# Layer 1 attention with stationary value heads and early normalisation, in a hybrid retention and attention trunk on eight cores

### Which function is being tuned?

```python
def swa_mixer(h, positions, w_qkv, b_qkv, w_out, q_gain, k_gain, sinks):
    g = SWA_Q_HEADS // SWA_KV_HEADS                       # 16 // 4
    proj = h @ w_qkv + b_qkv
    q, k, v = jnp.split(proj, cuts, axis=-1)
    q = rope(rmsnorm(to_heads(q, SWA_Q_HEADS), q_gain), positions, ROPE_DIMS, ROPE_THETA)
    k = rope(rmsnorm(to_heads(k, SWA_KV_HEADS), k_gain), positions, ROPE_DIMS, ROPE_THETA)
    v = to_heads(v, SWA_KV_HEADS)
    ...
    o, _ = banded_attn(q, k, v, SWA_WINDOW - 1, sinks.reshape(SWA_KV_HEADS, g))
    return from_heads(o).astype(h.dtype) @ w_out

# in banded_attn
    p = jnp.exp(s - m)
    den = jnp.sum(p, axis=-1, keepdims=True) + jnp.exp(sk - m)
    o = jnp.einsum('bhgnqk,bhnkd->bhgnqd', p, vb) / den

# in reference
    for layer in range(DEPTH):
        x = x + mixer(rmsnorm(x, norm_mix[layer]), ...)
        h = rmsnorm(x, norm_mlp[layer])
        x = x + jnp.square(jax.nn.relu(h @ mlp_w_up[layer])) @ mlp_w_down[layer]
```

### What was edited?

Layer 1 attention: the values lose their column of ones (`V1` is 64 wide per head). `Exp` sums the probabilities itself (`accum_out`); VectorE adds the sink, takes the reciprocal and scales the whole of `Z` (128 x 1024) before it is transposed. `values1` has the values of a head stationary and writes the transposed result directly, so `turn_out1` and `o1n` go. The orders of the three engines there are new. OB0, the first chunk of the output projection, gets a place of its own in the memory of staging buffers 6 and 7, which is used for it from layer 0's MLP on; it is split one step of the MLP after Q1. Six staging buffers are then in turn, until the load of UB2a, where 6 and 7 come back. GpSimd takes its part of W_lo (768 of 2048 columns) also for Q3, OB0 to OB3, UB0a to UB1b, and for KV0 and KV1 as before.

Layer 0's MLP: its first product begins with four steps on token tile 0 alone, and its last accumulation goes over all four sums with the first chunk before the second.

```diff
-    return (2, 3, 7, 0, 4, 5, 1, 6)[(r - LATE) % RAWS]
+    if r < LAST:
+        return SIX[(r - LATE) % 6]                         # SIX = (2, 3, 0, 1, 4, 5)
+    return ((6, 7) + SIX[(LAST - LATE) % 6:] + SIX[:(LAST - LATE) % 6])[(r - LAST) % RAWS]

-ALONE = ["EV0", ..., "UA2"] + W_NAMES[WI["Q2"]:]
+ALONE = ["EV0", ..., "UA2", "Q2"] + W_NAMES[WI["DB0a"]:]

 def values1(g):
     pe.wait_ge(zT_copied, g + 1)
     ...
-    for n in range(4):
-        for k in range(2):
-            at = 512 * k + 256 * (n % 2) + P * (n // 2)
-            last = mm(ps[:, 6 + g % 2, (HD + 1) * n:(HD + 1) * (n + 1)], PT_1[:, g % 2, at:at + P], V1[:, k, g, :],
+    for k in range(2):
+        for e in range(2):
+            at = 512 * k + 256 * e
+            last = mm(ps[HD * e:HD * (e + 1), 6 + g % 2, 0:256], V1[:, k, g, :], PT_1[:, g % 2, at:at + 256],
                       start=k == 0, stop=k == 1)
     last.then_inc(zv_done, 1)
-
-def turn_out1(g):
-    pe.wait_ge(o_normed, g + 1)
-    for c in range(2):
-        last = nc.tensor.transpose(ps[:, 6 + g % 2, P * c:P * (c + 1)], o1n[:, g % 2, P * c:P * (c + 1)], ident)
-    last.then_inc(oT_done, 1)

 def turn_probs1(g):
-    pe.wait_ge(z_exp, g + 1)
+    pe.wait_ge(z_ready, g + 1)

 # ScalarE
-    last = A(Z[g % 3][:, c], Z[g % 3][:, c], ACT.Exp, scale=nrh1[:, h:h + 1], bias=negm[:, h:h + 1])
+    last = A(Z[g % 3][:, c], Z[g % 3][:, c], ACT.Exp, scale=nrh1[:, h:h + 1], bias=negm[:, h:h + 1],
+             accum_out=den[:, h:h + 1])

 # VectorE, normalise1
-    dve.wait_ge(zv_done, g + 1)
-    o = ps[:, 6 + g % 2, 0:4 * (HD + 1)].rearrange("p (h d) -> p h d", h=4)
-    step.did(E.tensor_tensor(den[:, c]..., o[:, :, HD:HD + 1], es[:, c]..., ALU.add))
+    step.did(E.tensor_tensor(den[:, c], den[:, c], es[:, c], ALU.add))
     step.did(E.reciprocal(rden[:, c], den[:, c]))
-    E.tensor_tensor(o1n[:, g % 2, :]..., o[:, :, 0:HD], over(rden[:, c], 4), ALU.mult).then_inc(o_normed, 1)
+    E.tensor_tensor(z, z, rden[:, c]....to_broadcast([P, 4, 256]), ALU.mult).then_inc(z_ready, 1)

 # TensorE, the order in layer 1
-            turn_probs1(0)
-            project1(("Q", 2), ("Q2", "Q3"), 1, True, ks=range(4, 7))
+            project1(("Q", 2), ("Q2", "Q3"), 1, True, ks=range(4, 8))
+            turn_probs1(0)
+            turn_queries1(2)
             values1(0)
-            project1(("Q", 2), ("Q2", "Q3"), 1, True, ks=range(7, 8))
             turn_probs1(1)
-            turn_queries1(2)
-            turn_out1(0)
             scores1(2)
             values1(1)
...
 # layer 0's MLP, first product: tile 0 first
+                    pe.wait_ge(nT_lo, 2)
+                    for d in range(KD // 2):
+                        up_tile(d, 0)
...
+                    if (j, f) == (0, 0) and d < KD // 2:
+                        up_tile(d, 1)
+                        continue
...
 # layer 0's MLP, last sums
             finished(("DA%d" % j, "DA%d" % (j + 1)), lambda k, i: hidden0(j + k // 2, k % 2, i), (1, 0), 0,
-                     lambda: pe.wait_ge(a_lo, j + 2), both_turns(2, (1, 0)))
+                     lambda: pe.wait_ge(a_lo, j + 2), last_turns, by_chunk=True)
```

More of the change, by code:

```diff
@@ L47 @@
            + [n for j in range(N0 + 1) for n in (["UA%d" % j] if j < N0 else []) + (["DA%d" % (j - 1)] if j else [])
-              + (["Q0"] if j == EARLY + 2 else ["Q1"] if j == EARLY + 3 else [])]
+              + (["Q0"] if j == EARLY + 2 else ["Q1"] if j == EARLY + 3 else ["OB0"] if j == EARLY + 4 else [])]
            + ["KV0", "KV1", "Q2", "Q3"]
-           + ["OB%d" % c for c in range(4)]
+           + ["OB%d" % c for c in range(1, 4)]
            + [n for j in range(N1 + 1) for n in (["UB%da" % j, "UB%db" % j] if j < N1 else [])
@@ L60, in slot_of @@
         return W_SLOTS + int(n[1])
-    return (w - 2 * (w >= WI["EV0"]) - (w > WI["Q0"]) - (w > WI["Q1"])) % W_SLOTS
+    if n == "OB0":
+        return W_SLOTS + 2
+    return (w - 2 * (w >= WI["EV0"]) - (w > WI["Q0"]) - (w > WI["Q1"]) - (w > WI["OB0"])) % W_SLOTS
 W_AT = [slot_of(w) for w in range(len(W_NAMES))]
@@ L72 @@
 RAWS = 8
+LAST = RI["UB2a"]
+SIX = (2, 3, 0, 1, 4, 5)
 def raw_of(r):
@@ L114 @@
 OUT_PIECES = [(0, 512), (512, 768), (768, 1024)]
-ALONE = ["EV0", "EV1", "OA0", "OA1", "OA2", "OA3", "UA0", "UA1", "DA0", "UA2"] + W_NAMES[WI["Q2"]:]
+ALONE = ["EV0", "EV1", "OA0", "OA1", "OA2", "OA3", "UA0", "UA1", "DA0", "UA2", "Q2"] + W_NAMES[WI["DB0a"]:]
 POOL_TURN = [sum(n not in ALONE for n in W_NAMES[:w + 1]) for w in range(len(W_NAMES))]
+LAST_67 = [n for r, n in enumerate(STREAM) if r < LATE and RAW_AT[r] in (6, 7)][-1]
 def lo_cut(name):
@@ L180, in build_program @@
         raw01 = new("raw01", [P, 2, CHUNK])
+        raw67_at = here()
         raw67 = new("raw67", [P, 2, CHUNK])
@@ L212, in build_program @@
         W_hi_of = [W_hi[:, s, :] for s in range(W_SLOTS)] + [place("W_hi4", g_at, [P, CHUNK], f32r)[:, :],
-                                                            place("W_hi5", lo_at + 6144, [P, CHUNK], f32r)[:, :]]
+                                                            place("W_hi5", lo_at + 6144, [P, CHUNK], f32r)[:, :],
+                                                            place("W_hi6", raw67_at, [P, CHUNK], f32r)[:, :]]
         W_lo_of = [W_lo[:, s, :] for s in range(W_SLOTS)] + [place("W_lo4", pt_at, [P, CHUNK], f32r)[:, :],
-                                                            place("W_lo5", lo_at + 14336, [P, CHUNK], f32r)[:, :]]
+                                                            place("W_lo5", lo_at + 14336, [P, CHUNK], f32r)[:, :],
+                                                            place("W_lo6", raw67_at + 8192, [P, CHUNK], f32r)[:, :]]
         raw23 = place("raw23", v_at, [P, 2, CHUNK])
@@ L287, in build_program @@
         Gk = place("Gk", lo_at + 28672, [P, OWN, 256])
-        o1n = place("o1n", lo_at + 30720, [P, 2, 256])
-        V1 = place("V1", x_at, [P, OWN, KVH, HD + 1])
+        V1 = place("V1", x_at, [P, OWN, KVH, HD])
         Gq = place("Gq", lo_at + 6144, [P, D])
@@ L360, in build_program @@
             sem(n) for n in ("b_added", "kb_added", "l1_sq", "k1_ready", "q1_ready", "t1_done", "t1_copied")]
-        o_normed, oT_done = sem("o_normed"), sem("oT_done")
+        z_ready = sem("z_ready")
         sq_read = sem("sq_read")
@@ L439, in _ @@
                     sp.wait_ge(pv_done, OWN * 2)
+                if r in (LAST, LAST + 1):
+                    sp.wait_ge(*CHUNK_USED["OB0"])
                 if r in (LATE + 4, LATE + 5):
@@ L745, in sums_of, with finished @@
                 return last
-            def finished(names, lhs, tiles, bank, ready=lambda: None, turns=lambda n, k: None):
+            def finished(names, lhs, tiles, bank, ready=lambda: None, turns=lambda n, k: None, by_chunk=False):
                 sums = [(i, c) for i in tiles for c in range(2)]
                 order = [(n, k) for n in range(len(sums)) for k in range(4)]
-                if len(sums) > 2:
+                if by_chunk:
+                    order = [(n, k) for h in ((0, 1), (2, 3)) for n in range(len(sums)) for k in h]
+                elif len(sums) > 2:
                     order = [(n, k) for h in ((0, 1), (2, 3)) for n in range(2) for k in h] + order[8:]
@@ L818, in _, with up_tile @@
             finished(("OA2", "OA3"), lambda k, i: mixed(4 + k, i), (0, 1), 0, turns=attended)
+            def up_tile(d, i):
+                hi, lo = pair("UA0", P * d, P * d + P)
+                r = slice(P * i, P * (i + 1))
+                o = ps[:, 4, :].rearrange("p (l n) -> p l n", l=2)[:, :, r]
+                if d == 0:
+                    mm(o, hi, H_both[:, d, :, r], start=i == 0, stop=False, skip_group_check=True)
+                mm(o[:, 0, :], lo, H_hi[:, d, r], start=False, stop=False, skip_group_check=True)
+                if d > 0:
+                    mm(o, hi, H_both[:, d, :, r], start=False, stop=d == KD - 1, skip_group_check=True)
             def up0(j):
@@ L834, in up0 @@
                             pe.wait_ge(nT_lo, 3 + d // 4)
+                    if (j, f) == (0, 0) and d < KD // 2:
+                        up_tile(d, 1)
+                        continue
+                    if (j, f, d) == (0, 0, KD - 1):
+                        up_tile(d, 0)
+                        up_tile(d, 1)
+                        continue
                     w = 1024 * f + P * d
@@ L841, in up0 @@
                     else:
-                        mm(o[:, 0:2 * P], lo, H_hi[:, d, :], start=False, stop=False)
-                        last = mm(o, hi, H_both[:, d, :, :], start=False, stop=d == KD - 1)
+                        mm(o[:, 0:2 * P], lo, H_hi[:, d, :], start=False, stop=False, skip_group_check=(j, f) == (0, 0))
+                        last = mm(o, hi, H_both[:, d, :, :], start=False, stop=d == KD - 1, skip_group_check=(j, f) == (0, 0))
                 last.then_inc(u_done, 1)
@@ L862, in _, with last_turns @@
             pe.wait_ge(a_lo, j + 1)
+            def last_turns(n, k):
```

(96 more changed lines are left out.)

2 lines of the change are left out of this document (1 added, 1 removed).

### What does the profiler show before the change?

One profiled execution on the slowest core, in us unless ns is written; L12 is line 12 of the kernel. 1 busy time (PEld: TensorE's weight loads), 2 busy tenths in 40 slices (PEclk: granted clock), 3 DMA queues, 4 the chain that ended last, 5 costly groups with the idle time before them and its releaser, 6 DMA issues.

```text
span 586.3 us, 8558 instructions; the slowest of 8 cores (585.1 to 586.3 us)
## 1 busy us (share of the span) xinstructions
PE 562.5 (96%) x3416; PEld 472.2 (81%) x3416; DVE 402.7 (69%) x612; ACT 316.7 (54%) x380; POOL 182.4 (31%) x98
## 2 busy tenths in 40 slices
PE   0999999999999999999999999999999999999997
PEld 0989899888887678878888888888788686888885
DVE  6568835737965755487864455874487888988986
ACT  5694746231535567246453545463553776877762
POOL 2402996022442000003675466766422100000000
PEclk9999999999999999999999999999999999999999
DMA  8997554531062403599856546786523447999960
GB/s 257 335 324 238 187 172 150 182 110 35 7 209 72 146 2 108 171 313 336 291 209 221 207 146 215 259 244 215 216 72 108 145 136 238 302 345 335 339 241 36
DMA packets 17174, 115.42 MB, mean 197 GB/s; under 512 B 2032, under 2 KB 2544, under 8 KB 3696
## 3 DMA queue, kind: packets, MB, share of 16 engines
q1 hardware_dynamic: 15696, 108.98, 55.8%
q10 hardware_dynamic: 1440, 5.90, 3.4%
HBM read 114.35 MB, written 0.52 MB: 196 GB/s over the span
## 4 chain that ended last, share of the span: by engine, by line
PE 90%; DMA 4%; DVE 3%; ACT 2%; issue 1%; POOL 1%; DVEq 0%; SPq 0%; ACTq 0%; POOLq 0%
PE ps L464 22%; PE ps L466 21%; PE ps L465 21%; PE ps L843 9%; PE ps L842 5%; DMA raw<-xs_in 3%; PE ps L716 2%; PE ps L689 1%; PE ps L701 1%; PE ps L839 1%; DMA raw<-w_in 1%; PE ps L923 1%; PE ps L523 1%; DVE W_lo L1454 1%; PE ps L772 1%
## 5 line engine op out<-in xcount | busy, mean ns | idle before, releaser
L1454 DVE TENSOR_TENSOR W_lo<-raw,W_hi 128x1280 fp32r<-128x1280 f32 (+1 forms) x95 | 196.1, 2082 | 59.0 <-ACT W_hi L1065 58.8
L1065 ACT ACTIVATE W_hi<-raw 128x2048 fp32r<-128x2048 f32 x95 | 178.2, 1909 | 25.6 <-PE ps L466 15.7
L2059 POOL TENSOR_TENSOR W_lo<-raw,W_hi 128x768 fp32r<-128x768 f32 x47 | 133.8, 2867 | 175.0 <-ACT W_hi L1065 175.0
L464 PE MATMUL ps<-W_hi,hT_hi 128*128 128x512 f32 (+1 forms) x256 | 94.1, 368 | 14.6 <-DVE hT_lo L1462 14.1
L465 PE MATMUL ps<-W_lo,hT_hi 128*128 128x512 f32 (+1 forms) x256 | 91.9, 359 | 0.0
L466 PE MATMUL ps<-W_hi,hT_lo 128*128 128x512 f32 (+1 forms) x256 | 91.9, 359 | 0.0
L843 PE MATMUL ps<-H_both,W_hi 128*128 128x512 f32 x224 | 79.9, 396 | 0.0
L464 PE MATMUL ps<-W_hi,a_hi 128*128 128x512 f32 x192 | 75.2, 392 | 0.9 <-DVE a_lo L1837 0.9
L466 PE MATMUL ps<-W_hi,a_lo 128*128 128x512 f32 x192 | 74.7, 389 | 0.0
L465 PE MATMUL ps<-W_lo,a_hi 128*128 128x512 f32 x192 | 74.7, 389 | 0.0
L464 PEld LDWEIGHTS ps<-W_hi,hT_hi 128*128 128x128 f32 x256 | 49.2, 192 | 23.6 <-issue 17.2
(11 more groups left out here) (226 smaller groups left out, 897.2 us busy)
## 6 DMA issues: line engine op xcount, KB each, us to landing
raw<-w_in SPq DMA_DIRECT2D x92, 1024.0 KB, 6.9
raw<-xs_in SPq DMA_DIRECT2D x7, 1024.0 KB, 12.4
raw<-xt_in SPq DMA_DIRECT2D x3, 1024.0 KB, 16.3
nlm<-nlm_in ACTq DMA_DIRECT2D x2, 1024.0 KB, 7.7
gB<-gains_in ACTq DMA_DIRECT2D x3, 512.0 KB, 4.1
raw<-xt_in SPq DMA_DIRECT2D x2, 512.0 KB, 9.0
X<-xs_in ACTq DMA_DIRECT2D x1, 1024.0 KB, 5.0
bias<-bias_in ACTq DMA_DIRECT2D x1, 768.0 KB, 15.1
```

Source lines behind the costliest of these rows:

```text
L464: mm(o, a[0], b[0], start=first, stop=False)
L1065: A(W_hi_of[W_AT[w]], src, ACT.Copy).then_inc(w_hi, 1)
L1454: E.tensor_tensor(W_lo_of[s][:, c], raws[RAW_AT[RI[name]]][:, c], W_hi_of[s][:, c].bitcast(f32), ALU.subtract).then_inc(w_lo_dve, 1)
L2059: E.tensor_tensor(W_lo_of[s][:, c], raws[RAW_AT[RI[name]]][:, c], W_hi_of[s][:, c].bitcast(f32), ALU.subtract).then_inc(w_lo_pool, 1)
```

### What were the times without the change?

| | value |
|---|---|
| timed runs, us | 588.15, 632.89, 665.34 |
| profiled execution: its own time / span of its slowest core, us | 588.28 / 586.3 |
| spans of the eight cores, us | 585.1 to 586.3 |
| granted TensorE clock, as share of full | 0.999 to 1.0 on every core |
| busy share of the span: PE / PEld / DVE / ACT / POOL | 96% / 81% / 69% / 54% / 31% |
| instructions PE / DVE / ACT / POOL | 3416 / 612 / 380 / 98 |
| DMA | 115.42 MB, mean 197 GB/s |
| chain that ended last, by engine | PE 90%, DMA 4%, DVE 3%, ACT 2%, issue 1%, POOL 1% |

### What did the forecast say?

TensorE was taken to bound the kernel where the change acts. Passes 2.8 and 1.2 us, waits 1.9, other idle 0.5, less 0.7 for new waits, gave 5.7 us: from 588.3 to 582.6 us, between 578.5 and 587.5 us.

### What happened to the run time?

Change in run time: +0.52%.

The changed kernel takes 592.34 us in the median of its eight timed runs (590.59 us the shortest), the kernel before beside it 588.79 us. The ratio is 1.0052, with a 95% interval of 1.0039 to 1.0066: slower by 0.5%, about 3 us, where a gain of 5.7 us was forecast. In some executions of either kernel the cores of one die run far slower; both medians include such runs, while the ratio and all that follows leave them out.

What follows compares the result with a forecast made beforehand.

Steps and rivals of the forecast that it cites:

- The step that failed: Layer 1's attention: with TensorE as the bound, only fewer matmul passes and under 5 us of idle time could bring gain.
- 2.8 us for the values steps: Layer 1's attention: eight passes of 256 columns in place of sixteen passes, about 0.7 us off each of four groups.
- 1.2 us for the transposes of the result: Layer 1's attention: these transposes go, saving about 0.3 us each with the slower matmul after the switch, 1.2 us in all.
- The 0.7 us for new waits: Layer 1's attention: allowance against the gain, as VectorE scales 128 x 1024 probabilities per group while already 42.35 of 50 us busy.
- the old wait of 1.09 us for the third queries: TensorE's wait before the turned queries in layer 1's attention: nearly all of its 1.09 us was expected back.
- GpSimd's share: Between 450 and 500 us: GpSimd takes part of VectorE's splits, returning some 0.5 us of TensorE's other idle time.
- The two ends of layer 0's MLP: TensorE's waits there: half of 0.80 us at the start and about half of 0.90 us at the end come back.
- The last stage: From 500 to 550 us: work unchanged, DMA full but TensorE not waiting; expected to pass the gain on, with some risk.
- The strongest way to the slower side: Six staging buffers instead of eight and GpSimd late in the dense attention stage: TensorE waits for weights, kernel takes 593 us.

### Why was the prediction wrong?

The main cause of the measured slowdown of 0.52% is twofold. GpSimd's new parts of the weight splits hold up small VectorE instructions on the path of layer 1's attention, and the idle stretch of 2.30 us that the new order leaves on TensorE is followed by a fall of its granted clock. With the parts alone taken out the ratio to the kernel before was 1.0034 (1.0021 to 1.0047) in place of 1.0052 (1.0039 to 1.0066). With the parts kept and nine throwaway matmuls put into that stretch it was 1.0028 (1.0018 to 1.0039). These intervals overlap or touch that of the changed kernel. With both done it was 1.0005 (0.9995 to 1.0016), and this is clear of either one alone, so each cause is shown with the other one away.

This explains the loss, not the gain that failed to come. Call the time from the first scores to the first step of layer 1's MLP on TensorE the attention. With both causes away it takes 39.6 us where it took 38.4 us, and that cancels the 1.0 us that this kernel gained around layer 0's MLP.

**The step that failed** is "What the change can bring is therefore fewer matmul passes in layer 1's attention, and those few idle microseconds": from TensorE's busy share of over 94% there, the prediction took each pass saved as time saved, 2.8 us for the values steps and 1.2 us for the transposes of the result, as if TensorE would set the pace in the new order too. The passes did go: a values step takes 1.01 us of TensorE, where it took 1.81 us, and the result is no longer transposed. In the attention TensorE is busy for 32.8 us on a core at full clock, where it was 35.6 us: 2.8 us less, of the 4.0 us forecast. But its idle time there grew from 2.8 to 8.4 us, and it was 7.0 us with GpSimd's parts taken out.

The first half of the attention shows how. The measure is the time from the first scores to the turning of the third set of queries. In the kernel before TensorE set the pace up to the projection of these queries, which ended 11.4 us after the first scores; VectorE and ScalarE stood waiting for it, and the queries were turned at 13.32 us. VectorE's timeline before:

```profile
463.48 0.75 DVE L1862 SCALAR_TENSOR_TENSOR Gq<-ps,st,bias 128x512 f32<-128x512 f32 x1 [0.97 <-PE ps L466]
...
465.05 0.29 DVE L1893 TENSOR_TENSOR Gq<-ropeA,ropeB 128x128 f32<-128x128 f32 x1 [0.23 <-ACT sqq L1346]
```

So about 0.97 us was all that TensorE could save ahead of this projection before VectorE, busy with a split until 462.5 us, would hold it up instead (an estimate from the first row). The new order takes a values step and a set of transposes out from in front of the projection, which now ends 9.9 us after the first scores, and gains nothing by it. The queries are turned at 14.2 us, with or without nine throwaway matmuls on TensorE in between. With GpSimd's parts taken out they are turned at 13.32 us, with the scaling left out as well at 13.31 us; that this equals the 13.32 us of before is a coincidence, as another path ended there. The path is now one through VectorE and ScalarE: queries of group 1, maxima, exponential of group 1, squares of the third queries. The transposes and the values step that stood inside come behind it, where they are no longer hidden.

What made this path late in the new order is argued from the traces alone. Before, VectorE added the bias of group 1's queries 0.08 us ahead of the first scores, as soon as TensorE had them. With the parts taken out it does so 1.67 us behind the first scores, straight after a weight split of 2.29 us that the new order puts in front. No run moved this split, so its share is not shown.

**The 0.7 us for new waits** was the mis-sized term. The reason given, that VectorE scales 128 x 1024 probabilities while it was 42.35 of 50 us busy, points to the right engine. The new waits of TensorE in the profile are 1.39 us for the queries of group 1, 2.30 us for the scaled probabilities and 1.13 us for the scores' banks, and of the old wait of 1.09 us for the third queries, which was to come back nearly whole, 0.87 us are left on a core at full clock. The scaling alone is not the price, however. With the scaling left out (the attention's output is then not normalised) the kernel was at 1.0066 times the kernel before, no better, because the wait moved to the third queries and grew to 3.38 us.

**GpSimd's share was entered with the wrong sign.** The prediction had it bring 0.5 us. In the attention each of three parts of 1.8 us held a VectorE instruction on the chain: 1.79 us where 0.23 us is usual, 1.41 and 1.68 us where 0.16 to 0.17 us is. A split that VectorE shares takes 1.48 us and one that it does alone 2.28 us, so each part saves 0.8 us and costs 1.2 to 1.6 us when such an instruction is next in line. With the wait filled, and so all cores at full clock, taking the parts out brought the mean span of a core from 587.7 to 586.5 us, and the attention from 41.1 to 39.6 us. The Trainium skill's page "SBUF — State Buffer" states, under "Who interferes with whom", that a VectorE instruction with two SBUF inputs contends with a GpSimd instruction that reads SBUF, and that the order of issue decides which of the two blocks. It adds that tensor_scalar can take the shared ports too, in modes that it names. The trace agrees: the held instructions (two tensor_tensor of SBUF tiles, one tensor_scalar) started after GpSimd's part and end within 0.1 us of it, while the maxima that ran beside the second part, with one input in PSUM, kept their 0.42 us. With that rule the sign of this term could have been doubted beforehand.

**The clock was not in the prediction at all.** On the slowest core of the profile the granted clock was 1.00 before and during the idle stretch, and 0.50, 1.2 GHz of 2.4, from 464 to 467 us; what TensorE had done before it fell was to stand idle for 2.30 us. These are the windows of that core (us, PE busy, clock, DMA share and rate):

```profile
461.00:462.00 1.00, 0.42 (x2) 1.00 0.00 0
462.00:463.00 1.00, 0.00 (x0) 1.00 0.00 0
463.00:464.00 1.00, 0.28 (x2) 0.95 0.36 66
464.00:465.00 1.00, 1.00 (x7) 0.50 0.88 303
465.00:466.00 1.00, 0.90 (x5) 0.50 0.98 401
466.00:467.00 1.00, 1.00 (x6) 0.50 0.68 287
467.00:468.00 1.00, 1.00 (x8) 0.84 0.02 8
```

Cores of one execution differ in this: one core of the same profile stood idle for 2.25 us at the same place and kept its full clock. Over six runs the cores at full clock took 587.1 us, with a mean clock of 0.997 588.1 us, with 0.994 590.4 us, and the slowest of eight is what counts. With the throwaway matmuls in the wait, all 64 cores of eight runs had full clock. The Trainium skill's page "TensorE: Matmul & The Clock Gate" describes, under "What's actually happening", a gate that passes half of the clock's pulses when the engine has been idle; the two levels seen here are those.

**What held.** The two ends of layer 0's MLP were to bring 0.85 us of their waits of 0.80 and 0.90 us. From the last matmul ahead of the MLP to its first product it is now 0.24 us where it was 1.20 us, and from there to layer 1's first scores 198.12 us where it was 198.43 us: together 1.3 us, more than forecast (1.0 us without GpSimd's parts, where the second stretch takes 198.36 us). The last stage passed its time on without waiting for DMA, and the six staging buffers cost nothing: in no profile does TensorE show a wait for a load there. The strongest way to the slower side was named as a wait for weights with 593 us; the slowdown came by another way, and that 592.34 us lies near this figure is luck. The range ended at 587.5 us, the shortest timed run after was 590.59 us.

**What stays open.** Of the 1.2 us that the attention takes longer with both causes away, the scaling is about 0.6 us: with GpSimd's parts taken out, leaving the scaling out brought the attention of the cores at full clock from 39.6 to 38.9 or 39.0 us. What the other half is, the order of the steps, the early split on VectorE or else, was not told apart. Nor was it tried whether a later exponential of group 1 and earlier squares on ScalarE would let the saved passes count; the last instruction before the third queries waited 1.94 us for these squares with the parts and the scaling left out.

### What carries over to other kernels?

A high busy share of TensorE does not show that it will still set the pace after the change. At each place where engines meet, look at who waited for whom and for how long. Here VectorE waited 0.97 us for TensorE ahead of the third queries, and TensorE 1.09 us for VectorE behind them, so there was little room before the other chain took over. Two equal distances do not show one path: 13.3 us came about in two ways, told apart only by what ended the waits. When GpSimd is given work that reads SBUF, look at which small VectorE instructions will be next in line while it runs. And look at the granted clock behind a new wait: where the slowest of eight cores is timed, as here, a lowered clock on any one of them is the result.

### What did the runs show of the hardware?

- How often the clock fell followed the longest wait inside the attention, though not strictly. Cores with a mean clock below 0.999: none of 72 at 0.97 us (no GpSimd parts, the wait filled), none of 64 at 1.39 us (the wait filled), 13 of 48 at 1.82 us, 36 of 48 at 2.30 us, 40 of 72 at 2.88 us, 17 of 24 at 3.38 us, all of 32 at 4.44 us and all of 24 at 4.45 us. The kernel before, with 1.09 us, had none.
- The lowered clock can cost more than the wait ahead of it. With the parts taken out, and a wait of 1.82 us, the cores at full clock needed 39.6 us for the attention; one with a mean clock of 0.994 needed 42.35 us.
- Throwaway matmuls in a wait that another engine set were free and kept the clock: nine of 0.23 us left the start of the next step where it was, 12.25 us after the first scores.
- The hold-up between GpSimd and VectorE works in both directions. GpSimd's power of 4 columns took 2.18 us beside a VectorE split, where it took 1.01 us before without one, and 2.98 us beside a whole split of 2.29 us.
